# Output projection of a decoder trunk: token groups of 512, 512 and 8 in even tiles and four of 258 in odd tiles, in place of three of 344

### What is the reference?

```python
    mix = jnp.concatenate([fox_out.reshape(b, t, FOX_WIDTH),
                           o.reshape(b, t, GDN_WIDTH).astype(x.dtype)], axis=-1)
    x = x + mix @ w_out                      # 1024 x 1024 weights, 1032 tokens

    h2 = rms_norm(x, norm_ffn)
    gate, up = jnp.split(h2 @ w_up, 2, axis=-1)
    ...
    x = x + (jax.nn.silu(gate_c) * up) @ w_down
```

### Which lines change?

Even tiles are done in token groups of 512, 512 and 8 (the 8 are the decode tokens), odd tiles in four groups of 258. A group's bank is `4 * (n % 2) + g`. The semaphore counts that were multiples of NG become sums over the groups of the tiles before. The matmuls per tile are 72 in even tiles and 96 in odd ones, and the elementwise work on a group goes by the same columns. The up projection keeps its three groups of 344.

```diff
+        OUT_GROUPS = ([(0, 512), (512, 512), (SEQ, DEC)], groups(TOK, 4))
+
+        def out_groups(n):
+            return [slice(a, a + w) for a, w in OUT_GROUPS[n % 2]]
+
+        def out_count(n):
+            return sum(len(out_groups(m)) for m in range(n))
+
+        def out_bank(n, g):
+            return 4 * (n % 2) + g
...
-                for g in range(NG):
-                    mm = split_piece(pe, ps[:, g, 0:GRP], w_hi[:, 0, k], w_lo[:, 0, k],
-                                     mix_hi[:, k, group(g)], mix_lo[:, k, group(g)], k, n == 0, n == KC - 1)
+                for g, cols in enumerate(out_groups(0)):
+                    mm = split_piece(pe, ps[:, out_bank(0, g), 0:cols.stop - cols.start], w_hi[:, 0, k], w_lo[:, 0, k],
+                                     mix_hi[:, k, cols], mix_lo[:, k, cols], k, n == 0, n == KC - 1)
...
-                for g in range(NG):
+                for g, cols in enumerate(out_groups(n)):
                     if n >= 2:
-                        pe.wait_ge(x_added, n * NG + (g + 1 - 2 * NG))
+                        pe.wait_ge(x_added, out_count(n - 2) + g + 1)
                     for k in range(KC):
-                        mm = split_piece(pe, ps[:, NG * i + g, 0:GRP], w_hi[:, i, k], w_lo[:, i, k],
-                                         mix_hi[:, k, group(g)], mix_lo[:, k, group(g)], k, k == 0, k == KC - 1)
+                        mm = split_piece(pe, ps[:, out_bank(n, g), 0:cols.stop - cols.start], w_hi[:, i, k], w_lo[:, i, k],
+                                         mix_hi[:, k, cols], mix_lo[:, k, cols], k, k == 0, k == KC - 1)
                     mm.then_inc(out_done, 1)
...
             for g in range(NG):
-                pe.wait_ge(x_lo, NG * (KC - 1) + g + 1)
-                pe.wait_ge(x_added, NG * (KC - 1) - NG + g + 1)
+                pe.wait_ge(x_lo, out_count(KC - 1) + g + 2)
+                pe.wait_ge(x_added, out_count(KC - 2) + g + 1)
                 up_piece(0, 0, g)
...
             for n in range(KC):
-                for g in range(NG):
-                    act.wait_ge(x_added, NG * n + g + 1)
-                    act.activation(v.hi[:, n, group(g)], xT[:, n, group(g)], ACT.Copy, scale=v.norms[:, n, 1:2]).then_inc(x_hi, 1)
+                for g, cols in enumerate(out_groups(n)):
+                    act.wait_ge(x_added, out_count(n) + g + 1)
+                    act.activation(v.hi[:, n, cols], xT[:, n, cols], ACT.Copy, scale=v.norms[:, n, 1:2]).then_inc(x_hi, 1)
                     if n:
-                        act.wait_ge(totalled, NG * (n - 1) + g + 1)
-                    act.activation(square[:, group(g)], xT[:, n, group(g)], ACT.Square).then_inc(squared, 1)
-                    if g == NG - 2:
+                        act.wait_ge(totalled, out_count(n))
+                    act.activation(square[:, cols], xT[:, n, cols], ACT.Square).then_inc(squared, 1)
+                    if g == len(out_groups(n)) - 2:
...
             def add(n, g):
-                dve.wait_ge(out_done, NG * n + g + 1)
-                x = xT[:, n, group(g)]
-                dve.tensor_tensor(x, x, ps[:, NG * (n % 2) + g, 0:GRP], ALU.add).then_inc(x_added, 1)
+                dve.wait_ge(out_done, out_count(n) + g + 1)
+                cols = out_groups(n)[g]
+                x = xT[:, n, cols]
+                dve.tensor_tensor(x, x, ps[:, out_bank(n, g), 0:cols.stop - cols.start], ALU.add).then_inc(x_added, 1)
```

More of the change, by code:

```diff
@@ L2348, in _ @@
                 sp.dma_start(w_raw[:, n % 2], wo_view[:, :, n * P:(n + 1) * P]).then_inc(wo_loaded[n % 2], 16)
-                sp.wait_ge(x_added, NG * (n - 1))
+                sp.wait_ge(x_added, out_count(n - 1))
                 sp.dma_start(v.x_dram[:, n - 2], xT[:, n - 2]).then_inc(x_saved, 16)
@@ L2354, in _ @@
             for n in range(KC - 2, KC):
-                sp.wait_ge(x_added, NG * (n + 1))
+                sp.wait_ge(x_added, out_count(n + 1))
                 sp.dma_start(v.x_dram[:, n], xT[:, n]).then_inc(x_saved, 16)
@@ L2456, in _ @@
             for g in range(NG):
-                pe.wait_ge(x_lo, NG * (KC - 1) + g + 1)
-                pe.wait_ge(x_added, NG * (KC - 1) - NG + g + 1)
+                pe.wait_ge(x_lo, out_count(KC - 1) + g + 2)
+                pe.wait_ge(x_added, out_count(KC - 2) + g + 1)
                 up_piece(0, 0, g)
-            pe.wait_ge(totalled, NG * KC)
+            pe.wait_ge(totalled, out_count(KC))
             for g in range(NG):
@@ L2466, in _ @@
             for g in range(NG):
-                pe.wait_ge(x_added, NG * (KC - 1) + g + 1)
+                pe.wait_ge(x_added, out_count(KC))
                 up_piece(0, 1, g)
@@ L2566, in split_out @@
                 if n >= 2:
-                    act.wait_ge(out_done, NG * (n - 1))
+                    act.wait_ge(out_done, out_count(n - 1))
                 act.activation(w_hi[:, n % 2], w_raw[:, n % 2], ACT.Copy).then_inc(wo_hi, 1)
@@ L2572, in split_up @@
                 if isinstance(f, int):
-                    act.wait_ge(out_done, NG * (KC - 1 + i))
+                    act.wait_ge(out_done, out_count(KC - 1 + i))
                 else:
@@ L2690, in add @@
             def add(n, g):
-                dve.wait_ge(out_done, NG * n + g + 1)
-                x = xT[:, n, group(g)]
-                dve.tensor_tensor(x, x, ps[:, NG * (n % 2) + g, 0:GRP], ALU.add).then_inc(x_added, 1)
+                dve.wait_ge(out_done, out_count(n) + g + 1)
+                cols = out_groups(n)[g]
+                x = xT[:, n, cols]
+                dve.tensor_tensor(x, x, ps[:, out_bank(n, g), 0:cols.stop - cols.start], ALU.add).then_inc(x_added, 1)
             def low(n, g):
[L2696 to L2700, removed]
+                dve.wait_ge(x_hi, out_count(n) + g + 1)
+                cols = out_groups(n)[g]
+                dve.scalar_tensor_tensor(out=v.lo[:, n, cols], in0=xT[:, n, cols], scalar=v.norms[:, n, 1:2],
+                                         in1=v.hi[:, n, cols].bitcast(F32), op0=ALU.mult, op1=ALU.subtract).then_inc(x_lo, 1)
+                dve.wait_ge(squared, out_count(n) + g + 1)
+                dve.tensor_tensor(total[:, cols], total[:, cols], square[:, cols], ALU.add).then_inc(totalled, 1)
             for n in range(KC):
-                for g in range(NG):
+                for g in range(len(out_groups(n))):
                     add(n, g)
```

### What does the profiler show before the change?

How to read it: one execution, slowest core, us unless ns; L and a number is a source line. 1 busy time by engine, 2 the same in 40 slices (tenths; PEclk the granted TensorE clock), 3 DMA queues, 4 the chain that set the end, 5 groups by cost and what they waited for, 6 DMA issues and landing times. The chain is left out here.

```text
span 1798.1 us, 30576 instructions
## 1 busy us (share of the span) xinstructions
PE 1665.0 (93%) x10991; PEld 1572.3 (87%) x10991; DVE 954.7 (53%) x1711; ACT 684.7 (38%) x1083; POOL 524.3 (29%) x301
## 2 busy tenths in 40 slices
PE   6998998998898658988979999999999999999998
PEld 6997787797797458978969999999999999999997
DVE  4637558648648863364256454444444445445344
ACT  5425634634534622243253332222222222445344
POOL 4123323233232116234012222222222223445441
PEclk9899998998999768989989999999999999999999
DMA  5334453344343390003043311111111111311122
GB/s 156 102 114 116 130 149 101 106 142 125 105 143 106 109 343 21 1 27 106 1 144 98 106 45 42 44 46 47 47 47 47 47 47 47 112 48 53 42 65 95
DMA packets 213892, 156.04 MB, mean 87 GB/s; under 512 B 23617, under 2 KB 202721, under 8 KB 212848
## 3 DMA queue, kind: packets, MB, share of 16 engines
q1 hardware_dynamic: 168204, 117.85, 21.5%
q10 hardware_dynamic: 45064, 36.68, 6.5%
q0 software_dynamic: 512, 0.07, 0.1%
HBM read 122.90 MB, written 31.83 MB: 86 GB/s over the span
## 5 line engine op out<-in xcount | busy, mean ns | idle before, releaser
L207 PE MATMUL ps<-x_hi,w_hi 128*128 128x344 f32 x1584 | 508.3, 321 | 1.1 <-issue 1.1
L208 PE MATMUL ps<-x_lo,w_hi 128*128 128x344 f32 x1584 | 505.6, 319 | 0.0
L209 PE MATMUL ps<-x_hi,w_lo 128*128 128x344 f32 x1584 | 505.6, 319 | 0.0
L207 PEld LDWEIGHTS ps<-x_hi,w_hi 128*128 128x128 f32 x1584 | 297.7, 188 | 3.0 <-issue 1.4
L209 PEld LDWEIGHTS ps<-x_hi,w_lo 128*128 128x128 f32 x1584 | 298.0, 188 | 0.0
L208 PEld LDWEIGHTS ps<-x_lo,w_hi 128*128 128x128 f32 x1584 | 297.3, 188 | 0.1
L207 PE MATMUL ps<-h_hi,wm_hi 128*128 128x344 f32 x672 | 225.9, 336 | 2.5 <-ACT gdn_ext L1158 1.3
L2408 POOL TENSOR_TENSOR w_lo<-w_raw,w_hi 128x1024 fp32r<-128x1024 f32 x42 | 110.0, 2619 | 371.2 <-ACT w_hi L2576 371.2
L208 PE MATMUL ps<-h_lo,wm_hi 128*128 128x344 f32 x672 | 217.5, 324 | 0.0
L209 PE MATMUL ps<-h_hi,wm_lo 128*128 128x344 f32 x672 | 216.9, 323 | 0.0
L207 PEld LDWEIGHTS ps<-h_hi,wm_hi 128*128 128x128 f32 x672 | 129.0, 192 | 27.5 <-issue 19.3
(11 more groups left out here) (406 smaller groups left out, 2916.5 us busy)
## 6 DMA issues: line engine op xcount, KB each, us to landing
w_raw<-in_w_up SPq DMA_DIRECT2D x44, 512.0 KB, 3.9
k_past<-in_cache_k SPq DMA_DIRECT2D x256, 64.0 KB, 1.9
v_past<-in_cache_v SPq DMA_DIRECT2D x256, 64.0 KB, 2.0
wm_raw<-in_w_in ACTq DMA_DIRECT2D x28, 512.0 KB, 4.3
w_raw<-in_w_down SPq DMA_DIRECT2D x44, 256.0 KB, 2.7
gdn_scratch<-conv ACTq DMA_DIRECT2D x12, 528.0 KB, 3.4
xT<-x_scratch SPq DMA_DIRECT2D x1, 4128.0 KB, 13.6
x_scratch<-xT SPq DMA_DIRECT2D x8, 516.0 KB
```

The lines of the kernel that those rows point to most:

```text
L207: pe.matmul(out, w_hi, a_hi, start=first, stop=False)
L208: pe.matmul(out, w_hi, a_lo, start=False, stop=False)
L209: return pe.matmul(out, w_lo, a_hi, start=False, stop=last)
```

### What were the times without the change?

| | before |
|---|---|
| median of 3 runs | 1798.48 us (1797.03 to 1799.44) |
| span of the profiled execution | 1798.1 us |
| TensorE matmul busy, whole span | 1665.0 us (93%) |
| VectorE / ScalarE / GpSimd busy | 954.7 / 684.7 / 524.3 us |
| matmuls of the output projection, first and last start | 929.9 and 1022.9 us |
| matmuls of the output projection, 128x344 | 3 x 192 = 576 |

### Faster or slower?

New time over old: 1.0087, so slower.

The changed kernel takes 1815.11 us, the median of four runs (1811.17 to 1818.55), against 1797.76 us before (1796.81 to 1799.44): a ratio of 1.0087, 95% interval 1.0065 to 1.0108, or 11.7 to 19.4 us more. The profiled execution took 1811.17 us, with a span of 1809.6.

A forecast was written before the change was run, and what follows sets the result against it. TensorE alone was taken to bound the output projection; narrow matmuls added 6.5 us in tiles 2, 4 and 6 and 1.5 in tile 0, +8 us in sum, giving 1806.5 us, range 1801.5 to 1811.5.

The forecast's parts named there:

- TensorE alone sets the pace: Tile 1 to the output projection's end: TensorE busy 78.00 of 78.00 us, so finer or coarser handing over buys nothing.
- Wide matmuls cost their columns: Output projection: scaled by columns, a 512-wide matmul costs 234 ns, a 258-wide one 118; an even tile's 48 take 11.2 us.
- odd tiles stay as they are: Odd tiles of the output projection: 96 matmuls at 118 ns stay at 11.3 us a tile.
- a fixed price per matmul: Odd tiles of the output projection: possible extra cost of under 2 us more, beyond the +8 us sum.
- The rival: Even tiles: narrow weight loads hide entirely, fewer wide matmuls save a fixed price each; 1798 us, no change; same 0.13.
- A narrow matmul costs 90 ns: Tiles 2, 4 and 6: 24 added 8-column matmuls with barely hidden weight loads, 2.2 us per tile, 6.5 us in all.
- Tile 0 hides a third of it: Tile 0, also waiting for its input split at clock 0.82: of 2.2 us for narrow matmuls, 1.5 counted.
- The clock stays at 1.00: Tile 1 to the output projection's end: granted clock read as 1.00 before the change; no term for a fall.

### Why was the prediction right in its direction and too small?

The change made the kernel 17.4 us slower (1797.76 to 1815.11 us; by its interval 11.7 to 19.4), where 8 had been forecast. The main cause is the 24 matmuls of 8 columns per even tile. Each brings a full 128x128 weight load that its neighbours are too short to hide, 0.11 us where its columns would need some 4 ns: 10.1 of the 14.1 us by which the projection grew (93.11 to 107.18 us in the traces). Another 3.0 us come from a fall of TensorE's granted clock to 1.2 GHz, after two of the three long runs of these matmuls; the forecast had no term for it.

- **TensorE alone sets the pace, the smaller or larger pieces for the other engines cost nothing.** Right. TensorE is busy for 107.16 of 107.16 us after the change. With the four groups in odd tiles alone and the even tiles put back, the kernel's ratio to before was 1.0004 (0.9986 to 1.0022) and the projection took 94.0 us.
- **Wide matmuls cost their columns, odd tiles stay as they are.** Nearly. The 512-column matmuls start 233 ns apart (234 forecast), those of 258 columns 120 ns (118): 0.2 us more per odd tile, 0.9 us in all, inside the 2 us that had been left for a fixed price per matmul.
- **The rival: the weight loads of the narrow matmuls hide entirely, no change.** It failed. One load of each run is hidden, that of the first narrow matmul, and there the next one starts after 20 ns; all others are 0.11 us apart.
- **A narrow matmul costs 90 ns.** This term was mis-sized. The prediction had 119 ns as a bound from matmuls of 2 columns in the kernel before and marked it down to 90, since other work lay in that stretch. They start 111 ns apart, and the first wide matmul behind them loses another 0.09 us to its own load. A tile's run with this tail is 2.7 us, and each of tiles 2, 4 and 6 came out 2.45 us longer than before (13.76 and 11.31) with 0.09 us more in the tile behind: 7.6 us for the three where 6.5 were forecast. The number was there to be read: start by start, the 2-column matmuls in the kernel before are 0.111 to 0.112 us apart too. The 119 came from two other matmuls that stand between the 32: 3.7 us over 33 steps in place of 31 are 112 ns.
- **It is the load, and not something else in a small matmul.** With groups of 456, 456 and 120 columns, the 120-column matmuls also start 0.11 us apart, and the projection took 99.14 us against 104.15 with 8 columns and no fall of the clock; a fixed price with the columns on top would have gained nothing. Nor is it that matmuls adding into the same place wait for each other: the wide matmul behind a narrow run writes another group and is held up all the same, and the 2-column matmuls of the kernel before, which write separate columns, are 0.11 us apart. The Trainium skill, "TensorE: Matmul & The Clock Gate", section "LDWEIGHTS (loading the stationary operand)", gives a weight load as its columns over 1.2 in ns, which would be 107 ns for 128 columns as an estimate; the trace agrees, with 111.
- **Tile 0 hides a third of it.** It hid nothing: tile 0 went from 13.9 to 16.4 us, 2.5 where 1.5 had been counted. The wait for the split of the input lies ahead of the tile; inside it TensorE is never idle (the 9.96 us of idle time end with its first matmul), and the prediction's own row had it busy for 15.00 of 15.00 us.
- **The clock stays at 1.00.** This is the step that failed outright, and it was never written as a term: the granted clock was read off the projection before and kept, so that its cost stood at nothing without a reason. After the narrow runs of tiles 2 and 6 it fell to 0.50 for 3.4 us, in which the 258-column matmuls start 0.21 us apart instead of 0.12. Tiles 3 and 7 took 13.1 us each, tiles 1 and 5, where it did not fall, 11.63: 3.0 us for the two. The other terms as measured, 11.0 us, would have put the forecast at 1809.5, inside its range. The Trainium skill, same page, section "HAM oscillation — how this bites in real kernels", tells of the clock falling when TensorE waits between bursts; here it fell with no wait at all, and the measurement decides.

What brings the clock down is shown in part. Over three traces with runs of 24 matmuls of 8 columns (two of the change, one with the odd tiles put back to three groups), six of nine runs were followed by a fall. With the same matmuls spread in threes among wide ones there was none in three tiles, and the projection was 3.05 us shorter (104.15 against 107.20); with 120 columns in place of 8 there was none in three tiles either. This points to a long run of matmuls with few columns, and not to exposed loads as such; with three tiles each, luck is unlikely but not excluded. What picks the runs that are followed by a fall stays open.

A warning stood in the trace of the kernel before, in the very stretch from which the price of a narrow matmul was taken: a window over its 2-column matmuls, and one from their end on.

```profile
751.03:754.60 3.57, 3.57 (x35) 3.57 (x33) 0.73 (x5) 1.08 (x2) 0.00 (x0) 1.00 0.00 0
754.60:761.42 6.82, 5.67 (x27) 5.61 (x27) 1.67 (x8) 0.99 (x4) 0.00 (x0) 0.50 0.01 2
```

TensorE is busy for all of 3.57 us at a clock of 1.00, and then the clock is at 0.50 for 6.8 us; its 1.15 us of idle time lie behind the fall, before 756.62. The longest of these matmuls, 354 ns where the median is 251, is the last of them, in this fall. After the other stretch of such matmuls in that trace (882.2 to 886.0 us) the clock fell at 887.7, there with 1.25 us of idle time in between.

The sum for the projection: 2.5 (tile 0) + 7.6 (tiles 2, 4, 6) + 0.9 (odd tiles) + 3.0 (clock) = 14.0 us, against 14.1 in the trace and 8 forecast. The 14.1 lie inside the interval of the whole times; the other 3 us of the 17.4 are not attributed. The part ahead of the projection, which the change doesn't touch, moves the start of the projection between 927.4 and 934.2 us in the traces of the kernels here, and timed a second time, against other runs of the kernel before, the same change measured a ratio of 1.0071 (1.0051 to 1.0092), which agrees with 14 us.

### What carries over to other kernels?

Where every matmul brings its own 128x128 weight load and TensorE sets the pace, price a matmul as the larger of its columns and the exposed load. Here matmuls of 2, 8 and 120 columns all start 0.11 us apart, and those of 258, 344 and 512 columns 0.120, 0.157 and 0.233; at 0.455 ns a column the two meet near 240 columns, an estimate, since no width between 120 and 258 was run. Divide the tokens so that no group falls below that: three of 344 beat two of 512 with a remainder of 8. When a bound has been measured in the kernel's own trace, take it, or read the single starts behind it, and don't mark it down without a row. And a granted clock read before a change holds only as long as the engine is fed as it was; a run of near-empty matmuls may take it down for the work that follows.

### What did the runs show of the hardware?

The granted clock can fall although TensorE is shown as busy all the time. It fell 0.2 to 1.4 us after the end of 2.6 us of 8-column matmuls back to back with their weight loads, stayed at the lower level for 3.4 us and came back while 258- or 344-column matmuls ran. It did so in six cases of nine, after tiles 2 and 6 in two traces and after 4 and 6 in a third. In the kernel before it fell at the end of 3.6 us of 2-column matmuls, with TensorE busy until then.

An 8-column operation on VectorE, the low part of the decode tokens, took 2.25 us where the same operation on 258 columns takes 0.49 us alone. A weight split ran on GpSimd then, and both ended together (972.95 and 972.93 us). The timelines of VectorE and GpSimd in the kernel after:

```profile
970.70 2.25 DVE L2710 SCALAR_TENSOR_TENSOR x_lo<-xT,norms,x_hi 128x8 fp32r<-128x8 f32 x1 [1.01 <-ACT x_hi L2597]
...
974.70 0.49 DVE L2710 SCALAR_TENSOR_TENSOR x_lo<-xT,norms,x_hi 128x258 fp32r<-128x258 f32 x1 [0.58 <-ACT x_hi L2597]
```

```profile
970.56 2.37 POOL L2410 TENSOR_TENSOR w_lo<-w_raw,w_hi 128x1024 fp32r<-128x1024 f32 x1 [11.12 <-ACT w_hi L2579]
```

The other three even tiles show the same, 2.14 to 2.28 us for the 8-column operation, each ending within 0.04 us of a weight split on GpSimd; that one waits for the other is read from these times and was not tested by a run without the split. It cost nothing here, since TensorE did not wait for it.
